# Context tokens loaded a second time in a transposed layout, with their row factors spread over the partitions by two products

### What is the reference?

```python
def rmsnorm(x, g):
    xf = x.astype(jnp.float32)
    y = xf * lax.rsqrt(jnp.mean(xf * xf, axis=-1, keepdims=True) + EPS)
    return (y * g.astype(jnp.float32)).astype(x.dtype)

def modulate(h, shift, scale):
    return h * (1 + scale[:, None, :]) + shift[:, None, :]
...
        mod_l = jax.nn.silu(c) @ w_mod[l] + b_mod[l]
        mod_c = jax.nn.silu(c_ctx)[None, :] @ w_mod[l] + b_mod[l]
        ...
        h_l = modulate(rmsnorm(x, norm1[l]), sh1, sc1)
        h_c = modulate(rmsnorm(ctx, norm1[l]), sh1c, sc1c)
        out_c, out_l = mixer(h_c, h_l, ...)      # both are multiplied by w_in
        x = x + g1[:, None, :] * out_l
        h_l = modulate(rmsnorm(x, norm2[l]), sh2, sc2)
        x = x + g2[:, None, :] * ec_moe(h_l, ...)    # 16 experts, 32 tokens each
    return rmsnorm(x, final_norm)
```

### What was edited?

The context is loaded a second time by a further 1 MB transfer, from an array that the host has transposed, with features on the partitions. The transposes on TensorE and the scaling on ScalarE are gone. Behind unit 56 two products of the row factors, broadcast over 128 columns, with the identity write the factor of each token on every partition; VectorE multiplies the transposed context by them, and the modulation then works in SBUF.

```diff
-        ctx_x = carve(23808, TT, D)
+        ctx_x = carve(20480, TT, D)
+        ctxT = carve(23808, KC, T)
-        ctx_junk = [carve(20480 + D * t, D) for t in range(TT)]
...
             def turned(m, half):            # ScalarE
-                act.wait_ge(turn_full, FULL + 1 + i)
+                src = ctxT[:, 4 * half:4 * half + 4, :] if m else flat[2 + half].rearrange("p (k t) -> p k t", k=4)
+                if m:
+                    act.wait_ge(mod_sb, MOD_SUMS + 4 + half)
+                else:
+                    act.wait_ge(turn_full, FULL + 1 + i)
...
             pool.dma_start(ctx_x, w["ctx_2"].rearrange("b (t p) d -> p (b t) d", p=P)).then_inc(rows_in, 16)
+            pool.dma_start(ctxT, w["ctx_t"].rearrange("(c p) t -> p c t", p=P)).then_inc(rows_in, 16)
...
-                        if l + 1 == DEPTH and u == 61:
-                            pe.wait_ge(mod_add, 3 * l + 2)
-                            pe.wait_ge(norm_a, 5)
-                            half_to_features(ctx_x, 0)
-                        if l + 1 == DEPTH and u == 62:
-                            pe.wait_ge(mod_add, 3 * l + 3)
-                            pe.wait_ge(mod_sb, MOD_SUMS + 1)
-                            half_to_features(ctx_x, 1)
...
                             last.then_inc(mt_full, 1)         # behind unit 56
+                            pe.wait_ge(norm_v, 2)
+                            for t in range(TT):
+                                last = pe.matmul(psum[:, 4, t * P:(t + 1) * P], stat[:, t, 3:4].to_broadcast([P, P]), ident,
+                                                 start=True, stop=True)
+                            last.then_inc(mt_full, 1)
...
                     dve.wait_ge(mod_sb, MOD_SUMS + 3)         # VectorE, ctx_steps(58)
+                    dve.wait_ge(mt_full, 2)
+                    for half in range(2):
+                        v = ctxT[:, 4 * half:4 * half + 4, :]
+                        dve.tensor_tensor(v, v, psum[:, 4, 0:T].unsqueeze(1).to_broadcast([P, 4, T]), ALU.mult).then_inc(mod_sb, 1)
             def turned(m, half):            # VectorE
-                dve.wait_ge(turn_full, FULL + 1 + i)
+                src = ctxT[:, 4 * half:4 * half + 4, :] if m else flat[2 + half].rearrange("p (k t) -> p k t", k=4)
+                if m:
+                    dve.wait_ge(mod_sb, MOD_SUMS + 4 + half)
+                    dve.wait_ge(slots_free, (DEPTH - 1) * UNITS1 + unit_done(59))
+                else:
+                    dve.wait_ge(turn_full, FULL + 1 + i)
...
-                    act.wait_ge(rows_in, 16)
+                    act.wait_ge(rows_in, 32)
                     for t in range(TT):
-                        act.activation(ctx_junk[t], ctx_x[:, t, :], ACT.Square, accum_out=stat[:, t, 0:1]).then_inc(norm_a, 1)
+                        act.activation(ctx_x[:, t, :], ctx_x[:, t, :], ACT.Square, accum_out=stat[:, t, 0:1]).then_inc(norm_a, 1)
...
-                    act.wait_ge(norm_v, 2)
-                    for t in range(TT):
-                        act.activation(ctx_x[:, t, :], ctx_x[:, t, :], ACT.Copy, scale=stat[:, t, 3:4]).then_inc(norm_a, 1)
...
+    arrays["ctx_t"] = np.ascontiguousarray(np.asarray(inputs["ctx_2"])[0].T)
```

More of the change, by code:

```diff
@@ L567, in build @@
         sc_full = sem("sc_full")
-        FULL = 8 * DEPTH
+        FULL = 8 * DEPTH - 2
         PJ = (0, 1, 3, 0, 1, 3)
@@ L595, in build @@
         total2, var2, root2, r2 = [rms[:, 8 + 4 * i:12 + 4 * i] for i in range(4)]
-        NORM_V, NORM_A = 11, 12
+        NORM_V, NORM_A = 11, 10
         def eighths(v, k):
@@ L944, in gates_map @@
             def gates_map(i, c0, c1):
-                pe.wait_ge(rows_in, 32)
+                pe.wait_ge(rows_in, 48)
                 for c in range(c0, c1):
@@ L1549, in scale_gates @@
                 cs = slice(MD * h0, MD * h0 + 2 * MD)
-                dve.wait_ge(rows_in, 48)
+                dve.wait_ge(rows_in, 64)
                 dve.tensor_tensor(zg[:, t, cs], zg[:, t, cs], ml_row[:, cs], ALU.mult).then_inc(zg_sb, 1)
@@ L1699, in vector_block2 @@
             dve.scalar_tensor_tensor(out=amp2, in0=scale2, scalar=1.0, op0=ALU.add, op1=ALU.mult, in1=gain2).then_inc(mod_sb, 1)
-            dve.wait_ge(mod_sb, MOD_SUMS + 4)
+            dve.wait_ge(mod_sb, MOD_SUMS + 6)
             dve.tensor_tensor(wr[:, :, 0:NE], wr[:, :, 0:NE], amp2.unsqueeze(2).to_broadcast([P, KC, NE]), ALU.mult).then_inc(rt_v, 1)
@@ L1819, in gained @@
                 dve.tensor_tensor(xn[:, t, half], DB[t][:, n_, :], last_row[:, half], ALU.mult).then_inc(sc_v, 1)
-            dve.wait_ge(rows_in, 64)
+            dve.wait_ge(rows_in, 80)
             dve.wait_ge(norm_a, NORM_A + 8)
@@ L1853, in turned @@
                 i = 2 * (1 - m) + half
-                act.wait_ge(turn_full, FULL + 1 + i)
+                src = ctxT[:, 4 * half:4 * half + 4, :] if m else flat[2 + half].rearrange("p (k t) -> p k t", k=4)
[3 more added lines that the diff above has]
+                    act.wait_ge(turn_full, FULL + 1 + i)
                 act.wait_ge(mod_sb, MOD_SUMS + 3)
                 for k in range(4 * half + 2, 4 * half + 4):
-                    v = flat[2 + half][:, (k % 4) * T:(k % 4 + 1) * T]
+                    v = src[:, k % 4, :]
                     act.activation(v, v, ACT.Identity, scale=amp1[:, k, m:m + 1], bias=modT[:, k, m:m + 1]).then_inc(turn_a, 1)
@@ L1860, in turned @@
                 act.wait_ge(turn_a, TURN_A + 2 * i + 2)
-                act.activation(hT2_hi[:, 4 * half:4 * half + 4, T * (1 - m):T * (2 - m)],
-                               flat[2 + half].rearrange("p (k t) -> p k t", k=4), ACT.Copy).then_inc(h2_high, 1)
+                act.activation(hT2_hi[:, 4 * half:4 * half + 4, T * (1 - m):T * (2 - m)], src, ACT.Copy).then_inc(h2_high, 1)
             def x_squares(half):
@@ L2609, in turned @@
                 f = slice(T * (1 - m), T * (2 - m))
-                dve.tensor_tensor(hT2_lo[:, k, f], flat[2 + half].rearrange("p (k t) -> p k t", k=4), hT2_hi[:, k, f].bitcast(F32),
-                                  ALU.subtract).then_inc(h2_low, 1)
+                dve.tensor_tensor(hT2_lo[:, k, f], src, hT2_hi[:, k, f].bitcast(F32), ALU.subtract).then_inc(h2_low, 1)
             def weigh_squares(half):
                 for t in range(TT):
-                    dve.wait_ge(norm_a, 7 + 2 * half + t)
+                    dve.wait_ge(norm_a, 5 + 2 * half + t)
                     v = psum[:, 4 + 2 * half + t, :]
@@ L2629, in x_scale @@
                                          op0=ALU.mult, op1=ALU.add).then_inc(norm_v, 1)
-                dve.wait_ge(norm_a, 11)
+                dve.wait_ge(norm_a, 9)
                 dve.reciprocal(r2, root2).then_inc(norm_v, 1)
@@ L3024, in _ @@
                     act.activation(stat[:, :, 2:3], stat[:, :, 1:2], ACT.Sqrt).then_inc(norm_a, 1)
-                high_parts(54, 55)
-                if l + 1 == DEPTH:
-                    act.wait_ge(norm_v, 2)
-                    for t in range(TT):
-                        act.activation(ctx_x[:, t, :], ctx_x[:, t, :], ACT.Copy, scale=stat[:, t, 3:4]).then_inc(norm_a, 1)
-                high_parts(56, UNITS1 - 1)
+                high_parts(54, UNITS1 - 1)
             scalar_block2(act)
```

### What does the profiler show before the change?

The page is one execution under the profiler, slowest core; times in us unless marked ns, Lnnn a source line. Parts: engine busy times, 40 slices in busy tenths (PEclk is TensorE's granted clock), DMA queues, the critical chain, the costliest instruction groups (busy, mean ns, idle before and its releaser), DMA issues.

```text
span 1577.1 us, 17825 instructions
## 1 busy us (share of the span) xinstructions
PE 1431.2 (91%) x7537; PEld 1014.0 (64%) x7537; DVE 574.6 (36%) x885; ACT 555.4 (35%) x713; POOL 672.7 (43%) x187
## 2 busy tenths in 40 slices
PE   8999999999999999999999999999996676676667
PEld 6877788877887778887788888978842121121111
DVE  4532423336262242334643786768510010010001
ACT  6356443433535645444344444574310000000001
POOL 5846588755784658776555774010000000000000
PEclk9999999999999999999999999999998788787778
DMA  8534457588553445759826344113999999999997
GB/s 296 187 110 159 146 175 240 180 305 315 172 184 125 148 145 182 226 179 340 318 83 198 112 150 149 33 68 133 409 411 427 429 427 429 427 428 427 428 427 298
DMA packets 115516, 395.38 MB, mean 251 GB/s; under 512 B 5719, under 2 KB 9620, under 8 KB 101996
## 3 DMA queue, kind: packets, MB, share of 16 engines
q1 hardware_dynamic: 113372, 388.70, 66.3%
q0 software_dynamic: 1520, 4.49, 0.8%
q10 hardware_dynamic: 544, 1.05, 0.2%
HBM read 393.16 MB, written 1.05 MB: 250 GB/s over the span
## 4 chain that ended last, share of the span: by engine, by line
PE 76%; DMA 20%; DVE 2%; ACT 1%; issue 1%; SPq 0%; DVEq 0%; ACTq 0%
PE psum L2283 18%; PE psum L2285 18%; PE psum L2284 18%; DMA ring<-in_w_e_down 7%; PE psum L1241 7%; DMA ring<-in_w_e_gate 6%; DMA ring<-in_w_e_up 6%; PE psum L1156 2%; PE psum L2436 1%; PE psum L2463 1%; PE psum L1017 1%; PE psum L2327 1%; PE psum L2512 1%; DMA ring<-in_w_in 1%; PE psum L1094 1%
## 5 line engine op out<-in xcount | busy, mean ns | idle before, releaser
L657 POOL TENSOR_TENSOR ring_lo<-ring,ring_hi 128x2048 fp32r<-128x2048 f32 x118 | 538.0, 4565 | 231.2 <-ACT ring_hi L637 230.8
L2285 PE MATMUL psum<-ring_hi,hT_hi 128*128 128x512 f32 (+2 forms) x912 | 352.6, 387 | 0.0
L637 ACT ACTIVATE ring_hi<-ring 128x2048 fp32r<-128x2048 f32 (+1 forms) x127 | 239.9, 1889 | 318.3 <-DMA ring<-in_w_down 109.0
L2284 PE MATMUL psum<-ring_lo,hT_hi 128*128 128x512 f32 (+2 forms) x912 | 352.0, 386 | 0.0
L2283 PE MATMUL psum<-ring_hi,hT_lo 128*128 128x512 f32 (+2 forms) x880 | 348.1, 396 | 1.3 <-DVE hT_lo L2610 0.4
L1241 PE MATMUL psum<-arena 128*32 128x512 f32 x796 | 144.2, 706 | 63.5 <-DMA arena<-in_w_e_down 23.7
L2285 PEld LDWEIGHTS psum<-ring_hi,hT_hi 128*128 128x128 f32 x912 | 171.2, 188 | 34.7
L2283 PEld LDWEIGHTS psum<-ring_hi,hT_lo 128*128 128x128 f32 x880 | 165.3, 188 | 41.0 <-issue 6.9
L2284 PEld LDWEIGHTS psum<-ring_lo,hT_hi 128*128 128x128 f32 x912 | 171.5, 188 | 31.1
L1241 PE MATMUL psum<-ring,arena 128*32 128x512 f32 x720 | 132.1, 725 | 59.3 <-DMA ring<-in_w_e_gate 23.1
L1241 PEld LDWEIGHTS psum<-arena 128*32 128x32 f32 x796 | 32.4, 127 | 165.3 <-issue 73.2
(11 more groups left out here) (463 smaller groups left out, 1790.2 us busy)
## 6 DMA issues: line engine op xcount, KB each, us to landing
ring<-in_w_in SPq DMA_DIRECT2D x59, 1024.0 KB, 5.2
ring<-in_w_up SPq DMA_DIRECT2D x32, 1024.0 KB, 5.5
ring<-in_w_down SPq DMA_DIRECT2D x32, 1024.0 KB, 5.3
ring<-in_w_e_down SPq DMA_DIRECT2D x16, 2048.0 KB, 19.5
arena<-in_w_e_up SPq DMA_DIRECT2D x14, 2048.0 KB, 21.2
arena<-in_w_e_down SPq DMA_DIRECT2D x12, 2048.0 KB, 22.7
ring<-in_w_e_gate SPq DMA_DIRECT2D x12, 2048.0 KB, 23.5
arena<-in_w_e_gate SPq DMA_DIRECT2D x12, 2048.0 KB, 22.8
```

The source lines that it names most:

```text
L637: act.activation(slot_hi(u)[:, 0:c, :], slot(u)[:, 0:c, :], ACT.Copy).then_inc(hi_sb, 1)
L657: eng.tensor_tensor(slot_lo(u)[:, 0:c, :], slot(u)[:, 0:c, :], slot_hi(u)[:, 0:c, :].bitcast(F32), ALU.subtract).then_inc(done, 1)
L2284: pe.matmul(dst, hi(k0 + k), w_lo, start=False, stop=False)
L2285: last = pe.matmul(dst, hi(k0 + k), w_hi, start=False, stop=stop and k == nk - 1)
```

### How long did it take before?

| what | before |
| --- | --- |
| time, median of three runs | 1580.24 us (1580.19 to 1580.82) |
| span of the profiled execution | 1577.1 us |
| TensorE busy | 1431.2 us (91%) |
| VectorE / ScalarE / GpSimd busy | 574.6 / 555.4 / 672.7 us |
| bytes moved | 395.38 MB, mean 251 GB/s |
| transfers in the last third | 408 to 431 GB/s, slices 29 to 39 |
| chain that ended last | TensorE 76%, transfers 20%, VectorE 2%, ScalarE 1% |

### What was expected?

TensorE was taken as the bound in the first block's last down-product units: 1.74 us of transposes out, about 0.25 for two products, net about -1.5, about half a microsecond lost to the load, so about -1.0: 1579.2 us, range 1577.5 to 1581.5.

### What happened to the run time?

Run time stayed within half a per cent, up by 0.22%.

| what | before | after |
| --- | --- | --- |
| time, median of ten runs each | 1580.22 us (1578.88 to 1581.12) | 1583.68 us (1582.57 to 1584.90) |
| ratio to before | | 1.0022, 95% interval 1.0013 to 1.0030 |
| span of the profiled execution | 1577.1 us | 1581.9 us (its time 1583.72 us) |
| TensorE / VectorE busy | 1431.2 / 574.6 us | 1431.9 / 582.7 us |

A forecast was written before the change was run, and what follows sets the result against it.

The forecast's parts named there:

- The transposes: Last units of the first block's down product: two pieces of 0.87 us leave TensorE's chain, saving 1.74 us.
- The two products: Behind unit 56 on TensorE: two 128x128 products added, costing about 0.25 us.
- The extra load: Beside the first context load: 1 MB more, some 2.4 us at 427 GB/s; about half a microsecond of gain lost.
- little more than 1 us: Last quarter of a modulation weight: slack between landing at about 730.5 and TensorE taking it up at 731.88.
- beside the chain: Two scalings leave ScalarE, two multiplications join VectorE, off TensorE's chain; VectorE can modulate the context before the last two units.
- the turn of x earlier by as much as TensorE: Behind the products after unit 63: still ends on VectorE and ScalarE, but starts earlier by as much as TensorE does.
- The way to the other side: Modulation weight delayed by the full 2.4 us, later weight loads queue; two stalls outweigh 1.5 us: about 1582 us.

### Why was the prediction wrong?

The main cause of the slower time: the second load of the context, 1 MB, was put into a stretch where transfers already ran full (a share of 0.96 to 1.02 of the transfer engines' time), and it delayed the last quarter of a modulation weight that TensorE was about to take up. That weight landed after 12.0 us instead of 9.4; TensorE waited 2.56 us, and its next 32 products took 5.13 us instead of 3.57, because the clock granted behind the idle time was 1.2 GHz for some 3 us. With this load added alone to the kernel before, and no computation moved, the time rose by 3.81 us; the whole change cost 3.46 us.

Point by point:

- The transposes. That taking 16 transposes off TensorE saves 1.74 us was right: they stood in the chain, TensorE ran without a break on both sides, and in the changed kernel they are gone from it.
- The two products. They were put at 0.25 us, from six products on a constant that took 0.76 us. They took 0.45 us in the chain. The reading was wrong: the trace counts instructions, two for each such product, so the six were three products (the code asks for three), and two of them by that row come to 0.5 us.
- The extra load. This is the step that failed. The prediction named the right weight and the right wait, and then priced it at half a microsecond; by its own figures a delay of 2.4 us less a slack of 1.4 (730.5 to 731.88) would have been 1.0. Three sizes were off. The slack of "little more than 1 us" came from the median of five loads over 80 us (8.5 us), while the load that mattered took 9.4 and so landed at about 731.4, with some 0.5 us to spare. The load's delay was put at 2.4 us at the most and then discounted; it was 2.6 us, all of it. And the slow clock behind the wait, 1.56 us, was not in the sum. Wait and clock together are 4.1 us against the 0.5 that was forecast.
- VectorE and ScalarE "beside the chain", with the turn of x earlier by as much as TensorE. This was wrong in a smaller way, twice. There was hardly any room there: in the kernel before, GpSimd's low part of the second block's fourth unit, which follows the normalization of x, ended at 819.54, and TensorE took that unit up at 819.64. A TensorE that comes sooner waits, unless that low part comes sooner too. And the context steps on VectorE moved from PSUM to SBUF, and there they stood still while GpSimd computed: a pair took 6.41 and 2.43 us instead of 1.00. The chain of waits runs through the second pair to TensorE's wait of 0.75 us for that low part. How much of the wait the pair costs is not shown: with the load added alone, where a pair took 1.00 us, the low part began 110.91 us behind the transposes of unit 48, and in the changed kernel 110.84. The Trainium skill, SBUF — State Buffer, section "Who interferes with whom", states the standstill: a `tensor_scalar` that runs in a mode with two ports shares them with GpSimd, and whoever comes second waits for the whole instruction of the other. The traces agree: both pairs ended within 0.5 us of GpSimd's instruction (799.92 and 799.77; 806.26 and 805.79), and with the result written to PSUM instead a pair took 0.99 us.
- The sum of the measured terms: 2.56 of wait, 1.56 of clock, 0.45 of products, 0.75 and some 0.3 of waits for GpSimd's low parts of the fourth and third units, less 1.74 of transposes and 0.36 of a wait that the changed kernel no longer has, is 3.52 us. The 0.3 is read from a gap of 0.44 us between two products, 0.14 before; the low part there ended at 815.11 and the product began at 815.26. On TensorE, from the transposes of unit 48 to the first product behind the turn of x, the time grew by 3.64 us; the medians give 3.46. That the medians come so close is partly luck, since a fall of the clock near 1065 us, worth 1.6 us in the profiles, is in no term.
- The way to the other side. The prediction gave about 1582 us for it, by two stalls of one weight and the later ones. It was one stall, which with its slow clock cost 4.1 us, and TensorE did not wait for a later weight.

That the load's place is the cause, and not the moved compute, shows from the other side too: with all of the change kept and only the load issued some 65 us later, the wait and the slow products were gone and the kernel took 1580.80 us against 1580.75. It still gained nothing, since the load then delayed the weight of another unit (9.45 us to land, where 5.3 was usual) and VectorE and TensorE waited behind that, VectorE there for 4.64 us in one small step beside GpSimd. With the modulated context written to PSUM as well it took 1579.06 us, ratio 0.9995 with an interval of 0.9986 to 1.0004. In the stretch that the change touches this last form was 0.74 us shorter than before (0.57 counted on TensorE), which the times can't tell from nothing; of the 1.29 us that TensorE was relieved of, it gave back 0.39 in a wait for that low part and 0.58 in one for a modulation weight. The changed kernel with PSUM and the early load was not tried, so VectorE's share in the changed kernel rests on the trace.

### What carries over to other kernels?

Before a load is added, look for the load after it that lands last before its consumer, and price the slack from that one load and from the moment it is taken up, not from a median over a long stretch or a mean rate: here a full queue turned 1 MB into 2.6 us at the one consumer with 0.5 us to spare. A wait on TensorE can cost more than its length: behind the 2.56 us here the products ran at the lower clock and took 1.56 us more, while behind a wait of 1.59 us in the kernel with the later load the granted clock stayed at 1.00. Before time is taken off the bound engine, look how far ahead of it the others are: here a low part ended 0.1 us before TensorE took it up. When work moves from PSUM to SBUF on VectorE, check what GpSimd runs beside it.

### What did the runs show of the hardware?

- A stall of 2.56 us on TensorE was followed by some 3 us at a granted clock of 0.50 (1.2 GHz), which made 3.57 us of products into 5.13; with the extra load alone it was 2.7 us and 5.33. Waits of 0.75 us (changed kernel, at 823.48) and 1.59 us (later load, at 813.00) were followed by a clock of 1.00. An idle time of only 1.1 us between 1060 and 1070 us was followed by a lower clock (0.83 in two windows of 5 us) in the kernel after and by none in the profiled execution of before.
- A load issued from GpSimd's queue delays those of SyncE's: with 1 MB more from GpSimd the median landing of the down weights between 705 and 735 us went from 6.3 to 9.2 us. The Trainium skill, DMA: Bandwidth & Descriptors, section "Issuing engines are not separate DMA queues", says that loads from any engine run on the same 16 transfer engines and interleave; the traces agree.
- A VectorE step of 128x8 elements with both inputs in SBUF took 4.64 us beside a running GpSimd instruction, against 0.17 us otherwise, and ended within 0.02 us of that instruction (794.66 and 794.64, in the kernel with the later load).
